# Attention worked in pairs of heads: the place of the new scores among a step's TensorE work

## The edit

In `attention_pairs`, which writes the word list of both paired stages, the word S moves ahead of the first P of a step. A step of TensorE was W, P, S, P; it is W, S, P, P. Steps without a new pair (the last two of a stage) and the step without an earlier pair (the first) have the same order as before. No engine other than PE acts on W, P or S.

```diff
-        words += [f"W{s - 2}"] * out + [f"P{2 * s - 2}"] * last + [f"S{s}"] * now + [parts[0]] + [f"P{2 * s - 1}"] * last
+        words += [f"W{s - 2}"] * out + [f"S{s}"] * now + [f"P{2 * s - 2}"] * last + [parts[0]] + [f"P{2 * s - 1}"] * last
         words += [f"O{s - 2}"] * out + [f"Q{2 * s - 2} Q{2 * s - 1}"] * last + [parts[1]]
         words += [f"{name}{2 * s} {name}{2 * s + 1}" for name in "MEN"] * now + parts[2:]
```

## What the kernel has to compute

```python
def head(q, k, v, bias):                     # q, k, v: 256 x 64
    s = q @ k.T * 0.125 + bias               # scores, masked entries at -inf
    p = softmax(s, axis=-1)
    return p @ v
```

## Baseline

| quantity | value |
|---|---|
| time, median of 3 runs | 1386.82 us (1386.62 to 1388.71) |
| profiled execution: time, span | 1386.52 us, 1384.8 us |
| PE busy | 1372.4 us, 99% of the span |
| DVE busy | 890.1 us, 64% |
| ACT busy | 742.5 us, 54% |
| mean DMA rate | 184 GB/s |

### Its profile

One profiled execution on the slowest core, in us unless ns is written; L12 is line 12 of the kernel. 1 busy time (PEld: TensorE's weight loads), 2 busy tenths in 40 slices (PEclk: granted clock), 3 DMA queues, 4 the chain that ended last, 5 costly groups with the idle time before them and its releaser, 6 DMA issues.

```text
span 1384.8 us, 18120 instructions
## 1 busy us (share of the span) xinstructions
PE 1372.4 (99%) x7261; PEld 1154.2 (83%) x7261; DVE 890.1 (64%) x1037; ACT 742.5 (54%) x984; POOL 150.8 (11%) x251
## 2 busy tenths in 40 slices
PE   8999999999999999999999999999999999999998
PEld 7988888888888888878788888888888877888886
DVE  5986657665567666665876665665666656676663
ACT  6647556444455444555764444554444667554443
POOL 1000102111011111110211110121170100000000
PEclk9999999999999999999999999999999999999999
DMA  9854435756548656554357656485655644365550
GB/s 313 304 171 152 136 139 184 229 196 202 186 154 249 191 200 198 172 191 143 129 163 226 200 193 192 167 238 192 195 197 166 206 138 137 122 228 186 194 168 31
DMA packets 121362, 255.38 MB, mean 184 GB/s; under 512 B 6393, under 2 KB 32829, under 8 KB 121278
## 3 DMA queue, kind: packets, MB, share of 16 engines
q1 hardware_dynamic: 117036, 250.99, 55.4%
q0 software_dynamic: 4096, 3.15, 0.9%
q10 hardware_dynamic: 146, 0.07, 0.0%
HBM read 253.14 MB, written 1.05 MB: 184 GB/s over the span
## 4 chain that ended last, share of the span: by engine, by line
PE 97%; ACT 1%; issue 1%; DVE 0%; DMA 0%; POOL 0%; DVEq 0%; ACTq 0%; POOLq 0%
PE ps L1656 21%; PE ps L1364 18%; PE ps L1366 18%; PE ps L1365 18%; PE ps L1657 10%; PE ps L1352 1%; PE ps L1354 1%; PE ps L1353 1%; PE ps L1377 1%; PE ps L1387 1%; PE ps L1424 1%; PE ps L1469 1%; PE ps L1631 1%; PE ps L1397 1%; PE ps L1691 1%
## 5 line engine op out<-in xcount | busy, mean ns | idle before, releaser
L972 DVE TENSOR_TENSOR w_lo<-raw,w_hi 128x2048 fp32r<-128x2048 f32 x225 | 516.4, 2300 | 278.9 <-ACT w_hi L679 277.2
L679 ACT CAST w_hi<-raw 128x2048 fp32r<-128x2048 f32 x225 | 428.2, 1910 | 213.9 <-PE ps L1366 137.4
L1656 PE MATMUL ps<-hT,w_hi 128*128 128x512 f32 x1216 | 429.2, 397 | 0.0
L1657 PE MATMUL ps<-hT,w_lo 128*128 128x256 f32 x1216 | 340.7, 280 | 0.0
L1656 PEld LDWEIGHTS ps<-hT,w_hi 128*128 128x128 f32 x1216 | 228.3, 188 | 55.4 <-issue 0.2
L1364 PE MATMUL ps<-w_hi,yT_hi 128*128 128x512 f32 x640 | 252.8, 395 | 0.7 <-DVE yT_lo L1232 0.7
L1366 PE MATMUL ps<-w_hi,yT_lo 128*128 128x512 f32 x640 | 249.6, 390 | 0.0
L1365 PE MATMUL ps<-w_lo,yT_hi 128*128 128x512 f32 x640 | 249.3, 390 | 0.0
L1657 PEld LDWEIGHTS ps<-hT,w_lo 128*128 128x128 f32 x1216 | 229.5, 189 | 0.8
L1364 PE MATMUL ps<-w_hi,hT 128*128 128x512 f32 (+1 forms) x496 | 193.8, 391 | 0.0
L1366 PE MATMUL ps<-w_hi,hT 128*128 128x512 f32 (+1 forms) x496 | 188.6, 380 | 0.0
(11 more groups left out here) (196 smaller groups left out, 1253.5 us busy)
## 6 DMA issues: line engine op xcount, KB each, us to landing
raw<-ffn_wd SPq DMA_DIRECT2D x44, 1024.0 KB, 5.3
raw<-ffn_wg SPq DMA_DIRECT2D x40, 1024.0 KB, 5.6
raw<-ffn_wu SPq DMA_DIRECT2D x40, 1024.0 KB, 5.4
raw<-w_ff SPq DMA_DIRECT2D x32, 1024.0 KB, 5.9
raw<-diff_w_in SPq DMA_DIRECT2D x12, 1024.0 KB, 5.5
raw<-na_w_in SPq DMA_DIRECT2D x12, 1024.0 KB, 5.3
raw<-w_in SPq DMA_DIRECT2D x10, 1024.0 KB, 6.7
raw<-w_xkv SPq DMA_DIRECT2D x8, 1024.0 KB, 11.3
```

The source lines that it names most:

```text
L679: act.copy(hi_part(c), raw[:, c % NRAW, :]).then_inc(hi_done, 1)
L972: dve.tensor_tensor(lo_part(c), raw[:, c % NRAW, :], hi_part(c), ALU.subtract).then_inc(lo_done, 1)
L1656: pe.matmul(o, wh[:, i, cols], h_both[:, k, :, :], start=first and i == 0, stop=False)
L1657: ins = pe.matmul(o[:, 0:256], wl[:, i, cols], hT[0][:, k, :], start=False, stop=last and i == 3)
```

## Timing with the edit

Slower: a run takes 0.56% more time than it did.

The changed kernel took 1395.91 us (median of 6 runs, 1394.26 to 1396.65) beside 1386.74 us before (6 runs, 1386.5 to 1388.71): a ratio of 1.0056, 95% interval 1.0046 to 1.0067. (The ratio is not the quotient of the two medians, which is 1.0066.) It is slower by 9.2 us between these medians.

A forecast was written before the change was run, and what follows sets the result against it. TensorE's order was taken to bound the kernel (97% of the span). Exposed copies, 7 x 0.66 + 3 x 0.56 = 6.3 us, were added to the time before, giving 1393.3 us, 8 times in 10 within 1390.3 to 1396.0.

The forecast's parts named there:

- TensorE's order is the path: Paired stages: TensorE is 97% of the span, so an empty stretch put into its order reaches the end almost in full.
- The scores cost the same wherever they stand: TensorE in the paired stages: scores moved out of the gap between turns still cost their place, now behind the weighing.
- starting them earlier gives nothing back: VectorE's maxima start earlier when scores come a turn earlier, but TensorE waits for nothing there, so no time returns.
- The small extra: Possible added cost, unsized, where the scores now meet the evacuation of keys projected just before.
- The count of steps: Steps with both turns and new scores: seven in near (16 heads), three in moba (8 heads).
- The size of a step: Exposed ScalarE copy plus two hand-overs: 0.58 + 0.08 = 0.66 us in near, 0.48 + 0.08 = 0.56 us in moba.
- The hand-over from the end of ScalarE's copy to the start of the second turn: ScalarE back to TensorE: taken as the same 0.04 us shown from turn to copy.
- The rival that would have kept the time at 1387 us: Hand-overs between kinds of matmul shrink about 0.6 us a step, as much as the copy exposes; within 0.2% given 0.08.
- The central value: Whole kernel: 1393.3 us predicted, 8 times in 10 within 1390.3 to 1396.0; slower by over 0.2% given 0.90.

## Review

### Why the prediction was right in kind, and what it mis-sized

**The main cause.** The change makes the kernel 7.8 us slower, between runs with like starts. Two turns (transposes) of probabilities in a step share one bank, and the second may start only when ScalarE has copied the first out. The scores used to stand between the turns and covered the copy. Moved ahead of both, they leave TensorE idle while ScalarE copies, in ten steps: the wait of the turn for the copy rose from 0.2 to 7.3 us in the profile. With the copy of the first turn cut from 512 to 128 columns (384 to 128 in the stage with 8 heads), all else as in the changed kernel, the gap before the second turn fell by as much as the copy, 0.32 us, and the kernel by 2.6 us; the same cut in the old order moved nothing (0.1 us). With half of the scores computed a second time between the two turns, the changed kernel took no longer (0.1 us), so the stretch there is empty.

**TensorE's order is the path.** The prediction said that an empty stretch on TensorE goes to the end in full. Right: from the first scores to the last weighing of values the stage with 8 heads and the one with 16 lengthened by 2.0 and 5.8 us, the stretch behind them stayed within 0.1 us, and the kernel's time rose by their sum, 7.8 us.

**The scores cost the same wherever they stand, and starting them earlier gives nothing back.** Both right. From the start of the scores to that of the turn behind them it is 1.06 us before and 1.07 us after, in the 16-head stage. VectorE starts the maxima 0.60 us earlier in the step, but the list of TensorE's waits has none for them in either kernel. The small extra that the prediction allowed for, where the scores meet the keys' evacuation, did not come as a wait; the first step of that stage does cost 0.16 us more than the others (0.96 against 0.80), most likely at the hand-over from the projections to the scores, which no run separates.

**The count of steps.** Seven and three, right: with the change in the 16-head stage alone the kernel rose by 5.8 us, and 2.0 remain for the other.

**The size of a step.** This term was too small. The prediction put 0.66 us on a step of the 16-head stage and 0.56 on one of the 8-head stage, 6.3 us in all; 7.8 were measured between runs with like starts. Two sizes in it failed. The hand-over from the end of ScalarE's copy to the start of the second turn was taken to equal the one from turn to copy, 0.04 us. It took 0.14 us (1130.27 to 1130.41 in the changed kernel's trace). And the scores were charged with the 0.99 us between the end of the first turn's row and the second turn. They took 1.06: their row began 0.07 us before the row of the first turn ended (1123.17 against 1123.24). With nothing behind the first turn that overlap is gone, and the idle stretch counts in full. In the 16-head stage that makes 0.66 + 0.10 + 0.08 = 0.84 us, and the rows give 0.83 from the weighing's weight load to the second turn's matmul: 1130.41 - 1126.91 = 3.50 us after, 1124.23 - 1121.56 = 2.67 before. Of this 0.03 comes back behind the second turn, whose row is that much shorter (0.63 against 0.66): 0.80 us a step remain. In the 8-head stage two steps cost 0.70 us. The first costs 0.61: there ScalarE started the copy so late that the old order already waited 0.2 us for it, which the prediction left out when it counted three like steps.

On that hand-over: the Trainium skill's page "Perfetto Trace Analysis", section "Per-instruction lifecycle: what the profiler-reported window actually captures", says that a ScalarE instruction's reported end lies before its semaphore update has reached the other engines, and that a matmul's reported end is estimated from its size. The trace fits this: a release from ScalarE to TensorE took 0.14 us past the reported end, and one from TensorE to ScalarE only 0.03 us past the reported end. No run here shows how much of either lies in the signal and how much in the reported end. The two directions cannot be taken from each other.

**The rival that would have kept the time at 1387 us** was that hand-overs between kinds of matmul would shrink by what the copy exposes. They did not shrink. In the 16-head stage the 0.39 us behind the weighing and the 0.33 us behind the scores are there before and after; only the 0.17 us from the first turn to the scores went, and 0.98 came in at the second turn.

**The central value.** Every kernel's times fall into two groups, by whether the program's first products run quickly or slowly (an early and a late start, about 2 us apart). The forecast of 1393.3 us lies 1.1 us under the runs of the changed kernel with the early start (1394.35) and 2.6 us under its median (1395.91). The steps were sized 1.5 us too small (7.8 against 6.3); 0.3 of that was made up by the starting time of 1386.82 us, a median of two early runs and a late one, and 0.2 by what the forecast holds beyond its sum (1386.82 + 6.3 = 1393.1). The remaining 1.6 us are the starts: four of the changed kernel's six runs had the late one. That the median came out just inside the stated range, 0.1 us under its upper end, was in part luck; two of the six runs lie above it.

### What to carry to other kernels

When two pieces of work on the busiest engine share one buffer that another engine must empty between them, look at what stands between them in the queue: it is free cover, worth up to copy plus both hand-overs (0.77 us of idle here), and moving it away costs about that in every step (0.80 us here). Ask of each reordering not only what the moved work will wait for, but what its old neighbours will now wait for. Price a release from the row of that direction, from the end of the releasing instruction to the start of the released one, and compare runs with like starts, or the stages of two traces by themselves, before a difference of a microsecond or two is explained.

### What the runs showed of the hardware

The program's first long products run at one pace in some executions and at about half of it in others. The windows view of PE, in columns of stretch, us, busy (matmuls), granted clock, DMA share and GB/s, gives for the changed kernel's trace

```profile
12.80:15.00 2.20, 2.20 (x10) 1.00 1.10 369
15.00:17.50 2.50, 2.50 (x14) 1.00 1.03 410
```

and for the trace before

```profile
12.80:15.00 2.20, 2.20 (x20) 1.00 1.10 374
15.00:17.50 2.50, 2.50 (x24) 1.00 1.02 406
```

10 against 20 matmuls of one shape in the same 2.20 us, with a granted clock of 1.00, the level of 2.4 GHz, in both. The clock column does not show the difference. From 17.82 us on the pace is the same (1.12 us for eight). The quicker trace began slowly too: its 16 transposes at 7.87 us took 3.65 us, as in the slower trace, and 16 of the same shape at 29.84 us took 1.91. So both begin at the slow pace, and what differs is when it ends: ahead of 12.41 us in one, by 17.82 us in the other. The Trainium skill, "TensorE: Matmul & The Clock Gate", Part 1, says that TensorE starts at half its clock and that the length of the slow start differs from run to run of one kernel. The pace of these matmuls agrees; the granted clock in the rows does not, so the cause is left open here. In all six profiled executions, one of each kernel timed, the first eight products and the time go together: the three with 1.21 to 1.22 us are in the lower group of their kernel's times, the three with 2.08 us in the upper.

ScalarE's copy out of PSUM took 0.27 us for 128 columns, 0.48 for 384 and 0.58 to 0.59 for 512: about 0.8 ns a column over a fixed part of some 0.17 us. By this estimate no shorter copy would bring the exposed wait to nothing. Other work between the turns did nearly that: 0.13 us of idle TensorE were left in the step with half of the scores computed there again.
